# Norms in two batches between state updates, and one head's selections earlier, in the delta stage of a hybrid decoder step

**Trace summary.** How to read it: one execution, slowest core, us unless ns; L and a number is a source line. 1 busy time by engine, 2 the same in 40 slices (tenths; PEclk the granted TensorE clock), 3 DMA queues, 4 the chain that set the end, 5 groups by cost and what they waited for, 6 DMA issues and landing times. The chain is left out here.

```text
span 2135.5 us, 19188 instructions
## 1 busy us (share of the span) xinstructions
PE 1572.4 (74%) x5356; PEld 818.8 (38%) x5356; DVE 1465.4 (69%) x3504; ACT 497.8 (23%) x1356; POOL 840.6 (39%) x733
## 2 busy tenths in 40 slices
PE   5999759977768677776767775775666766676867
PEld 2548659854324333343323342332333323322311
DVE  3224444452798879888699997797677776784964
ACT  1213241131126112351222431121112120211211
POOL 0001026320144434345434454434765647563541
PEclk9999879968978798898799998988778877888989
DMA  4201040054499999899999899999899999999997
GB/s 192 81 4 40 5 149 1 1 190 163 169 420 357 393 418 420 335 375 419 418 420 406 354 419 419 418 419 404 299 415 418 407 419 375 419 400 407 406 420 311
DMA packets 111217, 667.65 MB, mean 313 GB/s; under 512 B 13132, under 2 KB 18540, under 8 KB 41288
## 3 DMA queue, kind: packets, MB, share of 16 engines
q0 software_dynamic: 83456, 587.24, 67.7%
q1 hardware_dynamic: 27656, 79.19, 9.9%
HBM read 657.59 MB, written 12.29 MB: 314 GB/s over the span
## 5 line engine op out<-in xcount | busy, mean ns | idle before, releaser
L1795 POOL DMA_INDIRECT ex_uv<-in_peer_uv_dram,ex_pick x544 | 682.5, 1255 | 865.0 <-PE ex_out L1888 344.7
L1888 PE MATMUL ex_out<-ex_uv,ex_diag 128*128 128x512 f32 (+1 forms) x1404 | 757.5, 683 | 288.2 <-ACT ex_diag L1867 261.9
L1810 DVE CUSTOM_DVE_ANT_0 ex_uv<-ex_uv,ex_xn 128x1024 f32<-128x1024 f32 x544 | 657.1, 1221 | 168.9 <-DMA ex_uv<-in_peer_uv_dram,ex_pick 160.9
L1888 PEld LDWEIGHTS ex_out<-ex_uv,ex_diag 128*128 128x128 f32 (+1 forms) x1404 | 271.1, 206 | 708.8 <-ACT ex_diag L1867 424.6
L1829 DVE SCALAR_TENSOR_TENSOR ex_hres<-ex_uv,ex_w,ex_hres 128x1024 f32<-128x1024 f32 x193 | 246.5, 1277 | 0.0
L1855 ACT ACTIVATE ex_ge<-ex_dots 128x2 f32<-128x2 f32 x272 | 55.3, 203 | 806.3 <-DVE ex_dots L1810 806.0
L1867 ACT ACTIVATE ex_diag<-sc_ident,ex_w 128x128 f32<-128x128 f32 x319 | 124.5, 391 | 200.3 <-DVE ex_w L1820 198.3
L2073 PE MATMUL r_pq<-ex_ring,r_xnT 128*128 128x512 f32 (+1 forms) x160 | 84.7, 673 | 23.0 <-DMA ex_ring<-in_peer_wq_dram 14.9
L1230 POOL DMA_INDIRECT sa_region<-in_cache_rows_dram,sa_page_row x64 | 69.0, 1079 | 21.2 <-issue 19.2
L398 PE MATMUL pj_acc<-sw_w_rest,sh_mixX 128*128 128x512 f32 (+3 forms) x160 | 64.5, 546 | 0.0
L333 DVE COPY sh_h_tok<-pj_acc 128x512 f32<-128x512 f32 (+3 forms) x10 | 5.7, 572 | 79.1 <-PE pj_acc L398 79.1
(11 more groups left out here) (470 smaller groups left out, 2095.2 us busy)
## 6 DMA issues: line engine op xcount, KB each, us to landing
ex_ring<-in_peer_wq_dram SPq DMA_DIRECT2D x40, 512.0 KB, 9.9
ex_ring<-in_w_o_dram SPq DMA_DIRECT2D x24, 512.0 KB, 10.3
ex_uv<-in_peer_uv_dram,ex_pick POOLq DMA_INDIRECT x544, 14.0
pj_w_conv<-in_w_in_dram SPq DMA_DIRECT2D x3, 2048.0 KB, 7.8
sw_w_rest<-in_w_in_dram SPq DMA_DIRECT2D x5, 912.0 KB, 17.0
as_win<-in_win_rows_dram SPq DMA_DIRECT2D x8, 512.0 KB, 7.9
out_dram<-in_state_win_kv_dram SPq DMA_DIRECT2D x1, 4064.0 KB
sg_cs<-in_w_in_dram SPq DMA_DIRECT2D x3, 912.0 KB, 10.1
```

The costliest lines, as they stand in the source:

```text
L1795: pool.indirect_dma_start(self.uv[:, j % SLOTS, :], None, self.I["peer_uv"], bass.IndirectOffsetOnAxis(self.pick[:, m % 2, k:k + 1], 0))\
L1810: dve.tensor_tensor_reduce(u, u, self.xn[:, m % 2, :], 1.0, 0.0, ALU.mult, ALU.add, self.dots[:, n // BATCH % 2, at:at + 1])\
L1888: mm = pe.matmul(self.out[0:r, half, :], self.diag[:, i % D_SLOTS, 0:r], self.uv[:, s, c:c + 512], start=(j == ours[0]), stop=(j == ours[-1]))
```

**Timings so far.**

| what | before |
|---|---|
| time, median of 3 runs | 2140.48 us (2139.14 to 2142.03) |
| the profiled execution's own time | 2137.2 us |
| its span, first to last instruction | 2135.5 us |
| mean granted TensorE clock | 0.870 |
| PE / DVE / ACT / POOL busy | 1572.4 / 1465.4 / 497.8 / 840.6 us |
| delta stage, from its last tile's scan to the barrier | about 424 to 454 us of the span |

**Reference program.**

```python
def step(s, xs):
    u_i, w_i, a_i, qd_i, kd_i, gl_i = xs
    v_new = u_i - w_i @ s
    o_i = qd_i @ s + a_i @ v_new
    s = s * gl_i[..., None, None] + jnp.swapaxes(kd_i, -1, -2) @ v_new
    return s, o_i
...
o_g, s_new = gated_delta_chunked(qg, kg, vg, gdec, beta, s0)
o_g = (rmsnorm(o_g, gdn_norm) * jax.nn.silu(z)).reshape(B, L, GDN_V)
# s_new is an output too: gdn_prompt (4 heads x 128 x 128) and
# gdn_sample (8 sequences x 4 heads x 128 x 128)
```

**Patch.** The inverse norms are taken in two batches, tiles 0 to 2 and then tile 3 with the sample, and these, the gating and the turning back stand between the sample's state updates from the third (q = 2) on. On GpSimd the second head's selections come after the first tile's scaled keys and ahead of the other tiles'. The arithmetic is the same.

```diff
--- before.py
+++ after.py
@@ -751,16 +751,12 @@
                                                         scalar=v["nbe"][0:N, SM, h:h + 1], in1=vb[0:N, SM, h, :],
                                                         op0=ALU.mult, op1=ALU.add)
                     last.then_inc(rs_ok, 1)
-            dve.wait_ge(t1_ok, NP + 1)
-            finish(SM)
-            finish(NP - 1)
-            for q in range(2, 2 * GH):
-                update_sample(q)
-            dve.wait_ge(ss_ok, GH * TILES)
-            dve.tensor_scalar(v["ss"][:, :, :], v["ss"][:, :, :], 1.0 / P, EPS, ALU.mult, ALU.add).then_inc(yq_ok, 1)
-            dve.wait_ge(rst_ok, 1)
-            step(dve.reciprocal(v["rst"][:, :, :], v["rst"][:, :, :]))
-            for m in range(TILES):
+            def inverse(part, n):
+                ss = v["ss"][:, part, :]
+                dve.wait_ge(ss_ok, GH * n)
+                dve.tensor_scalar(ss, ss, 1.0 / P, EPS, ALU.mult, ALU.add).then_inc(yq_ok, 1)
+
+            def gated(m):
                 r = ROWS[m]
                 dve.wait_ge(zg_ok, m + 1)
                 for h in range(GH):
@@ -769,6 +765,26 @@
                                                     in1=S.zs[0:r, m, h * P:(h + 1) * P], op0=ALU.mult,
                                                     op1=ALU.mult)
                 last.then_inc(og_ok, 1)
+
+            dve.wait_ge(t1_ok, NP + 1)
+            finish(SM)
+            finish(NP - 1)
+            inverse(slice(0, 3), 3)
+            update_sample(2)
+            dve.wait_ge(rst_ok, 1)
+            step(dve.reciprocal(v["rst"][:, 0:3, :], v["rst"][:, 0:3, :]))
+            gated(0)
+            inverse(slice(3, TILES), TILES)
+            update_sample(3)
+            gated(1)
+            gated(2)
+            dve.wait_ge(rst_ok, 2)
+            step(dve.reciprocal(v["rst"][:, 3:TILES, :], v["rst"][:, 3:TILES, :]))
+            gated(3)
+            update_sample(4)
+            gated(SM)
+            for q in range(5, 2 * GH):
+                update_sample(q)
 
         @block.scalar
         def _(act):
@@ -827,10 +843,12 @@
                     act.activation(Y[0:N, 1, :, :], pb[5][N:2 * N, :, :], ACT.Copy).then_inc(qs_ok, 1)
                 if m >= 1:
                     squares(m - 1)
+            act.wait_ge(yq_ok, 1)
+            act.activation(v["rst"][:, 0:3, :], v["ss"][:, 0:3, :], ACT.Sqrt).then_inc(rst_ok, 1)
             squares(NP - 1)
             squares(SM)
-            act.wait_ge(yq_ok, 1)
-            act.activation(v["rst"][:, :, :], v["ss"][:, :, :], ACT.Sqrt).then_inc(rst_ok, 1)
+            act.wait_ge(yq_ok, 2)
+            act.activation(v["rst"][:, 3:TILES, :], v["ss"][:, 3:TILES, :], ACT.Sqrt).then_inc(rst_ok, 1)
             for m in range(TILES):
                 r = ROWS[m]
                 act.wait_ge(ogT_mm, m + 1)
@@ -897,9 +915,11 @@
             for m in range(NP):
                 pool.tensor_tensor(L[:, m, :, :], kn[:, m, :, :], bc(v["ek"][:, m, :], P, P), ALU.mult)\
                     .then_inc(kd_ok, 1)
-            for h in range(1, GH):
-                if h >= 2:
-                    pool.wait_ge(sds_mm, 2 * (h - 1))
+                if m == 0:
+                    for b in range(DEC_BATCH):
+                        select(1, b)
+            for h in range(2, GH):
+                pool.wait_ge(sds_mm, 2 * (h - 1))
                 for b in range(DEC_BATCH):
                     select(h, b)
 
@@ -1065,11 +1085,7 @@
                 for h in range(GH):
                     mm = pe.matmul(pb[3][:, h, :], aT[:, m, h, :], Y[:, 0, h, :], start=True, stop=True)
                 mm.then_inc(at_mm, 1)
-            for q in range(2, 2 * GH):
-                sample_state(q)
-            pe.wait_ge(r_ok, GH * NP)
-            pe.wait_ge(t1_ok, NP + 1)
-            for m in range(TILES):
+            def turn_back(m):
                 r = ROWS[m]
                 pe.wait_ge(og_ok, m + 1)
                 if m >= 2:
@@ -1077,6 +1093,20 @@
                 for h in range(GH):
                     mm = pe.transpose(pb[m % 2][:, h, 0:r], T[0:r, m, h, :], S.ident[0:r, 0:r])
                 mm.then_inc(ogT_mm, 1)
+
+            pe.wait_ge(r_ok, GH * NP)
+            pe.wait_ge(t1_ok, NP + 1)
+            sample_state(2)
+            sample_state(3)
+            turn_back(0)
+            turn_back(1)
+            turn_back(2)
+            sample_state(4)
+            turn_back(NP - 1)
+            sample_state(5)
+            turn_back(SM)
+            sample_state(6)
+            sample_state(7)
 
 
 NH = 8
```

**After the run.** Change in run time: +0.39%.

| what | before | after |
|---|---|---|
| time, median of 16 runs each | 2140.48 us | 2148.1 us |
| lowest and highest of them | 2134.26, 2145.71 | 2142.77, 2158.22 |
| ratio, 95% interval | | 1.0039 (1.0026 to 1.0051) |
| the profiled execution's own time | 2137.2 us | 2152.0 us |
| its span | 2135.5 us | 2150.3 us |

The change makes the kernel 7.6 us slower, a small loss; by the interval it lies between 5.6 and 10.9 us, clear of no change. Predicted were 2148.0 us. The granted clocks in the table are those of the two profiled executions. Over all runs listed with a clock its median is 0.865 before (34 runs) and 0.864 after (16 runs), so the runs show no lower clock behind the change.

The account below looks back on a forecast made before the run. The delta stage's end was taken as the last state update plus 9.7 us for the store; that update comes 8.4 us later, less a little overlap, plus 7.5 us: 2148.0 us, between 2144.0 and 2151.0.

Parts of the forecast that it names:

- filled gaps: VectorE between the sample's state updates: idle gaps, 3.5 us by the timeline, would be partly filled in return.
- What ends the stage: Delta stage's closing barrier: waits for the 2048 KB samples' state store; last eviction of turned-back rows ends 2.6 us before.
- A constant behind the last update: Tail of the delta stage: the stage ends 9.7 us after the last state update, before and after the change.
- The schedule: Estimated tail times: finish 433.95, gating 0 436.5, squares awaited until 437.9, last update near 452.4 against 444.03, 8.4 us later.
- The strongest way out: Tail, TensorE at full clock, VectorE never waiting: last update near 448.1, plus 4.1 us, 2144.6, just within 0.2%.
- The moved selections: Second head's selections (4.64 us) ahead of three 1.04 us key scalings wanted only from 410 on: nothing.
- Passing through: Later stages begin behind the barrier, so the 8.4 us delay passes through, less a little mis-timed overlap: plus 7.5 us.

**Why the prediction was right, and what in it was only an estimate.**

The main cause of the loss is the order of work ahead of one transfer. The delta stage ends when the 2 MB store of the samples' states has landed; the store waits for the last of eight state updates; and the change puts the gating of all five tiles (VectorE) and their turning back (TensorE) ahead of the last updates. Counted from the end of the prompt scan, the store goes out at 21.05 us where it went at 12.74, and the next stage begins 7.8 us later. The median time rose by 7.6 us, from 2140.48 to 2148.1. With the gating and the turning back put behind the updates again, and all else of the change kept, the kernel took 2140.45 us, as much as before. The mechanism that the prediction summed up held; what it said of filled gaps did not, and that its number came within 0.1 us is in part luck.

- **What ends the stage.** The prediction read the store as what the barrier waits for, with the last evictions 2.6 us before it and so free. It held: with the store left out, the stage of the kernel before ended 2.35 us earlier and that of the kernel after 8.69 us earlier, and the two tails then differed by 1.45 us.
- **A constant behind the last update.** The prediction put the barrier 9.7 us behind the last update, in both kernels. Before, it was 444.03 to 453.7; after, 453.14 to 462.3, which is 9.2 us. The stretch is 0.5 us shorter, which the prediction did not see. From the store's issue to the barrier it is 9.1 us in the kernel after, in the one with gating and turning back behind the updates, and in the one with TensorE's products put ahead of the turning back; only the trace of before has 9.6 us, where the store's last packets trail until 452.8. The Trainium skill, "DMA: Bandwidth & Descriptors", in the section on the anatomy of one DMA, gives for DMAs issued from GpSimd about 2.0 us of fixed cost plus the bytes at 436 GB/s. It lays most of that fixed cost to the receipt of the write in the target memory. This store is issued from SyncE, so the page's figures serve only as a comparison; by them the store would take an estimated 6.8 us. Measured were 9.1 us. The fixed part is of the page's size (9.1 us less 7.2 us for 2.1 MB at 290 GB/s leaves 1.9 us), but the rate is not, and of this part about 1.0 us lies ahead of the first bytes (issued at 453.17, first bytes at 454.1) and about 0.8 behind the last (461.5, barrier at 462.3), so that the receipt is not most of it here.
- **How late the last update comes.** The schedule gave 8.4 us. Measured were 9.1 us, of which 0.8 us lay ahead of the tail (that execution's scan ended 0.8 us later), so 8.3 us. Its steps held as well, each less this 0.8 us: the first gating ends at 436.5 (predicted 436.5), the second batch can start at 437.7 (437.9), the sample's gating ends at 446.4 (446.4), the last product at 451.2 (450.9).
- **The filled gaps.** The prediction said that VectorE's idle gaps between updates, 3.5 us, would be partly filled in return. They were not: ahead of the same four updates VectorE now waits 1.92, 0.89, 1.12 and 0.58 us, 4.5 us in all, where it waited 1.08, 0.58, 1.28 and 0.58 us before, and another 1.2 us for ScalarE's squares. The work between the updates delayed TensorE's products too: a product stands behind the turning back on TensorE, or waits until the update two before it has freed its buffer. The schedule itself had these waits in its times.
- **Two engines, not one.** The prediction ran the delay through both engines' orders and did not say how it divides. Counted from the end of the scan, the next stage began at 22.67 us with both engines doing the updates' work first, at 27.40 us with that order on TensorE alone, and at 30.98 us in the kernel after: VectorE's order costs 4.7 us and TensorE's another 3.6 us.
- **The strongest way out.** It was TensorE at full clock and VectorE never waiting, with the last update at 448.1, for plus 4.1 us. It did not come: from 436 us on the windows of the tail show a granted clock of 0.50, the lower level, and VectorE waited for products ahead of the last four updates. The figure was also too high: in the kernel after, VectorE takes 18.4 us from finishing the last tile to the last update, 5.7 us of them waits, so its own work is 12.7 us. Put behind 433.95 that ends at 446.6 and makes plus 2.6 us; 448.1 comes out only with the schedule's wait of 1.4 us for ScalarE's squares left in.
- **The moved selections.** Predicted as nothing. The later tiles' scaled keys are ready at 396.8 where they were at 389.8 before; the product with the second tile's keys starts only at 412.55. The kernel with the gating and the turning back put behind the updates kept both the selections and the two batches and took 2140.45 us, so together they cost nothing that can be seen. They were not run alone.
- **Passing through.** The prediction took 0.9 us off its 8.4 us for overlap it might have mis-timed and let the rest reach the end. No row stood behind the 0.9 us, and no run shows such an overlap: the traces lose 8.3 us up to the store's issue and, in kernels whose stores land equally fast, 8.3 us up to the next stage. Without the 0.9 us the forecast would have been 2148.9 us. The medians give 7.6 us, with an interval from 5.6 to 10.9 us, which holds 7.5, 7.8 and 8.3 alike, so that the agreement within 0.1 us is luck. The two profiled executions lie 14.8 us apart, 8.6 us of it at the start of the next stage. The other 6.2 us come from stages that the change does not touch, and belong to the executions: the kernel with the gating and the turning back behind the updates, whose next stage began only 1.0 us later than that of before, still had a span of 2146.8 us in its profile, 11.3 us longer, with a median of 2140.45 us.

**What to carry to other kernels.**

Where a stage closes with a store, ask first what that store waits for. Work whose result nobody takes before the barrier is free beneath the transfer as long as it ends before the transfer lands, and costs most of its length when it stands ahead of the transfer's last input: here 4.7 us for 5.33 us of gating on VectorE, and 3.6 us for some 5 us of turning back on TensorE. Filling an engine's idle gaps is worth nothing by itself: here the work put into VectorE's gaps held up the updates, and new gaps opened behind it. To compare two executions, count from an event that the change does not reach: the start of this tail moved by up to 2.4 us between the profiled executions and the stages behind it by up to 10 us, while the stretch from the scan's end to the last update repeated within 0.01 us where the order was the same.

**What the runs showed of the hardware.**

The store of 2 MB out of SBUF moved at 290 GB/s whether the engines worked beside it (before) or all stood idle (after, in the windows shown above), so the idle engines made it no faster. A window of before, with PE, VectorE and ScalarE at work:

```profile
448.00:450.00 2.00, 2.00 (x9) 1.44 (x8) 2.00 (x8) 1.19 (x2) 0.00 (x0) 0.50 1.05 290
```

Slices of the profile with the loads of later stages reach 420 GB/s. From issue to barrier the store took 9.1 us in three traces and 9.6 us in the fourth. Executions of one and the same kernel spread by 15 us (after, 2142.77 to 2158.22), twice what the change costs. The end of the scan, reached by unchanged work but for the selections, moved between 430.43 and 432.83 us over the six profiled executions, one of each kernel.
